# Local attention: value products of even and odd heads as two column tiles, one eviction per unit and engine

### What is the reference?

```python
s = jnp.einsum('bnqhgd,bnkhd->bnhgqk', qb, kk).astype(jnp.float32) * (hd ** -0.5)
s = jnp.where(valid[None, :, None, None], s, -jnp.inf)
m = jnp.maximum(jnp.max(s, axis=-1, keepdims=True), sink)
p = jnp.exp(s - m)
denom = jnp.sum(p, axis=-1, keepdims=True) + jnp.exp(sink - m)
o = jnp.einsum('bnhgqk,bnkhd->bnqhgd', (p / denom).astype(v.dtype), vv)
return o.reshape(bsz, seqlen, nh, hd)
```

### What does the change do?

The products of the two column ranges of `pT` are issued apart, each with 256 columns: that of the first range writes PSUM partitions 0 to 63, that of the second partitions 64 to 127, both into columns 0 to 255 of the same bank. A unit with two key blocks has four matmuls instead of two. ScalarE and VectorE each evict 128 partitions x 256 columns in one instruction instead of 64 x 256 in two.

```diff
--- before.py
+++ after.py
@@ -855,11 +855,8 @@
                     if u % 2 == 0 and u // 2 + 3 < KD:
                         high(u // 2 + 3)
                     act.wait_ge(pv_ok, u + 1)
-                    for odd in range(2):
-                        last = act.activation(ob[0][odd * HD:(odd + 1) * HD, 2 * h:2 * h + 2, n * P:(n + 1) * P],
-                                              ps[0:HD, PV, odd * W:(odd + 1) * W].rearrange("p (a b) -> p a b", a=2),
-                                              ACT.Copy)
-                    last.then_inc(ob_hi, 1)
+                    act.activation(ob[0][:, 2 * h:2 * h + 2, n * P:(n + 1) * P],
+                                   ps[:, PV, 0:W].rearrange("p (a b) -> p a b", a=2), ACT.Copy).then_inc(ob_hi, 1)
                     if u % 2 and u // 2 + 2 < KD:
                         keep(u // 2 + 2)
 
@@ -921,13 +918,9 @@
                     if u % 2 == 0 and u // 2 + 3 < KD:
                         low(u // 2 + 3)
                     dve.wait_ge(ob_hi, u + 1)
-                    for odd in range(2):
-                        rows = slice(odd * HD, (odd + 1) * HD)
-                        last = dve.tensor_tensor(ob[1][rows, 2 * h:2 * h + 2, n * P:(n + 1) * P],
-                                                 ps[0:HD, PV, odd * W:(odd + 1) * W].rearrange("p (a b) -> p a b", a=2),
-                                                 ob[0][rows, 2 * h:2 * h + 2, n * P:(n + 1) * P].bitcast(F32),
-                                                 ALU.subtract)
-                    last.then_inc(ob_lo, 1)
+                    dve.tensor_tensor(ob[1][:, 2 * h:2 * h + 2, n * P:(n + 1) * P],
+                                      ps[:, PV, 0:W].rearrange("p (a b) -> p a b", a=2),
+                                      ob[0][:, 2 * h:2 * h + 2, n * P:(n + 1) * P].bitcast(F32), ALU.subtract).then_inc(ob_lo, 1)
 
             @block.tensor
             def _(pe):
@@ -981,10 +974,11 @@
                     pe.wait_ge(pT_ok, u + 1)
                     if u:
                         pe.wait_ge(ob_lo, u)
-                    if n:
-                        pe.matmul(ps[0:HD, PV, :], v[:, h, n - 1, :], pT[:, b, 0, :], start=True, stop=False)
-                    pe.matmul(ps[0:HD, PV, :], v[:, h, n, :], pT[:, b, 1, :], start=(n == 0),
-                              stop=True).then_inc(pv_ok, 1)
+                    for half in range(0 if n else 1, 2):
+                        for odd in range(2):
+                            last = pe.matmul(ps[odd * HD:(odd + 1) * HD, PV, 0:W], v[:, h, n - 1 + half, :],
+                                             pT[:, b, half, odd * W:(odd + 1) * W], start=(half == 0 or n == 0), stop=(half == 1))
+                    last.then_inc(pv_ok, 1)
                     next(ahead, None)
                     next(ahead, None)
```

### Where does the old version spend its time?

The page is one execution under the profiler, slowest core; times in us unless marked ns, Lnnn a source line. Parts: engine busy times, 40 slices in busy tenths (PEclk is TensorE's granted clock), DMA queues, the critical chain, the costliest instruction groups (busy, mean ns, idle before and its releaser), DMA issues. The chain is left out here.

```text
span 2920.8 us, 38579 instructions
## 1 busy us (share of the span) xinstructions
PE 2797.0 (96%) x14122; PEld 2413.1 (83%) x14122; DVE 1834.5 (63%) x3319; ACT 1233.3 (42%) x2201; POOL 709.4 (24%) x480
## 2 busy tenths in 40 slices
PE   7999999999999999999999999899989989999999
PEld 5789568799999999997888888788778767888887
DVE  5435643469988999567888888645935554444442
ACT  4434652343337777223333333467436643222222
POOL 0013210023323334454332322044034430000000
PEclk8999999999999999999999999999999989999999
DMA  3211212444347999999999999577475331332232
GB/s 131 86 36 68 67 51 86 166 136 151 112 145 262 360 341 356 340 391 346 360 363 353 362 360 352 197 215 211 142 210 146 104 139 54 116 101 90 97 109 72
DMA packets 273355, 568.12 MB, mean 195 GB/s; under 512 B 46048, under 2 KB 162656, under 8 KB 263616
## 3 DMA queue, kind: packets, MB, share of 16 engines
q1 hardware_dynamic: 232960, 422.11, 43.3%
q0 software_dynamic: 36864, 134.23, 11.8%
q10 hardware_dynamic: 3392, 9.96, 1.0%
HBM read 482.18 MB, written 84.02 MB: 194 GB/s over the span
## 5 line engine op out<-in xcount | busy, mean ns | idle before, releaser
L44 PE MATMUL gla_to_pe_ps<-hh,pe_uh 128*128 128x384 f32 x1024 | 349.0, 341 | 12.9 <-DVE pe_ul L1727 6.8
L45 PE MATMUL gla_to_pe_ps<-hl,pe_uh 128*128 128x384 f32 x1024 | 343.8, 336 | 0.0
L46 PE MATMUL gla_to_pe_ps<-hh,pe_ul 128*128 128x384 f32 x1024 | 343.8, 336 | 0.0
L44 PE MATMUL gla_to_pe_ps<-pe_vh,pe_whi 128*128 128x512 f32 x768 | 300.4, 391 | 4.3 <-DVE pe_vl L1880 4.3
L46 PE MATMUL gla_to_pe_ps<-pe_vh,pe_wlo 128*128 128x512 f32 x768 | 299.9, 391 | 0.0
L45 PE MATMUL gla_to_pe_ps<-pe_vl,pe_whi 128*128 128x512 f32 x768 | 299.8, 390 | 0.0
L1705 POOL DMA_INDIRECT pe_gu<-in_u_rows,pe_urow x128 | 200.4, 1566 | 274.5 <-DVE pe_gu L1841 261.5
L1715 POOL DMA_INDIRECT pe_gv<-in_v_w,pe_vrow x128 | 159.2, 1243 | 330.4 <-DVE pe_acc L1850 304.6
L44 PEld LDWEIGHTS gla_to_pe_ps<-hh,pe_uh 128*128 128x128 f32 x1024 | 193.5, 189 | 14.6 <-issue 14.4
L45 PEld LDWEIGHTS gla_to_pe_ps<-hl,pe_uh 128*128 128x128 f32 x1024 | 193.4, 189 | 0.3
L1648 ACT ACTIVATE pe_whi<-pe_hw 128x768 fp32r<-128x768 f32 x64 | 54.2, 847 | 330.0 <-PE gla_to_pe_ps L46 254.1
(11 more groups left out here) (608 smaller groups left out, 6912.0 us busy)
## 6 DMA issues: line engine op xcount, KB each, us to landing
pe_first_u<-in_u_w SPq DMA_DIRECT2D x128, 512.0 KB, 6.0
pe_v_raw<-in_v_w SPq DMA_DIRECT2D x128, 512.0 KB, 8.2
hidden_scratch<-pe_hs SPq DMA_DIRECT2D x64, 384.0 KB, 7.6
gate_scratch<-pe_stage SPq DMA_DIRECT2D x48, 512.0 KB, 9.9
pe_hw<-hidden_scratch SPq DMA_DIRECT2D x64, 384.0 KB, 4.9
pe_gate<-gate_scratch SPq DMA_DIRECT2D x64, 384.0 KB, 5.7
gf_raw<-in_gdn_w SPq DMA_DIRECT2D x16, 1024.0 KB, 7.5
sc_first_raw<-in_sc_w SPq DMA_DIRECT2D x16, 1024.0 KB, 4.9
```

Source lines behind the costliest of these rows:

```text
L44: pe.matmul(out, lh, rh, start=start, stop=False)
L45: pe.matmul(out, lh, rl, start=False, stop=False)
L46: return pe.matmul(out, ll, rh, start=False, stop=stop)
```

### What were the times without the change?

| | |
|---|---|
| median of 3 runs | 2924.97 us (2920.23 to 2926.94) |
| span of the profiled execution | 2920.8 us |
| PE busy | 2797.0 us (96%) |
| DVE busy | 1834.5 us (63%) |
| ACT busy | 1233.3 us (42%) |
| mean granted TensorE clock | 0.982 |

### Did it help?

The edit saved 0.57% of the run time.

The changed kernel takes 2906.32 us (median of 5 runs, 2905.13 to 2909.89) against 2922.56 us before (5 runs): ratio 0.9943, 95% interval 0.9932 to 0.9953, so 13.7 to 19.9 us less, 16.2 by the medians. The forecast was 2915.0 us with a range from 2909 to 2925. The forecast started from 2924.97 us, the median of the 3 runs known then; with two more runs the kernel before stands at 2922.56 us.

What follows compares the result with a forecast made beforehand. TensorE was taken to bound the kernel between about 304 and 400 us; savings of 8.7 us in value products plus 0.8 and 0.4 in evictions made about 10 us less, 2915.0 us, range 2909 to 2925.

Steps and rivals of the forecast that it cites:

- TensorE (PE) binds, and what it saves is the span's: Attention, about 304 to 400 us: PE limits, other engines have room, so PE's saving of 8.7 us shortens the span.
- The cost of the products on two tiles: Attention's value products: 1.22 us per full unit instead of 1.86, 0.70 per short one instead of 0.95, saving 8.7 us.
- The evictions: End of the attention: one instruction per engine instead of two saves 0.8 us after the last unit, 0.4 just before.
- The rest of the program: Code outside the attention: the prediction gave it no term, so no change in time.
- full overlap: Value products in the attention: the two column tiles overlap completely, giving 2912 us; no chance of its own stated.
- The strongest counter-case: Value products: no tile overlap, weight loads exposed, PE loses about 8 us, ending at 2932 us; slower was given 0.04.

### Why was the prediction right in direction and too small?

**Main cause, shown.** The two 256-column halves of each value product now run at the same time on two column tiles of TensorE, which is the engine that sets the length of the attention. A unit with two key blocks takes 1.01 instead of 1.86 us of TensorE and one with a single block 0.58 instead of 1.00, together 12 x 0.85 + 4 x 0.42 = 11.9 us, and the attention went from 105.67 to 93.61 us. With the same instructions put on one tile a unit took 1.87 us and the attention 104.84 us; with every product computed twice on two tiles it took 104.75 us again. Of the measured 16.2 us this explains 12.

**TensorE (PE) binds, and what it saves is the span's.** Right in the attention. From 330 to 380 us PE was busy for all 50.00 us after the change as before, with DVE at 32.90 and ACT at 34.95 us, and only one new wait of 0.5 us appeared.

**The cost of the products on two tiles.** This step failed in size. The prediction took 1.22 us per full unit and 0.70 per short one, because the order alternates the tiles only after two instructions and the weight loads double. Both reasons were wrong: with all four instructions of one tile ahead of those of the other, the worst order for strict sequence, a unit took 1.02 us, and the split with its doubled loads on one tile took 1.87 us where it had been 1.86. The overlap is full: by an estimate from 1.87 and 1.01 us, four pairs of about 0.22 us and 0.15 us to start. The term was 8.7 us and measured 11.9. The attention scores, which run on half of the array's rows, already stood in the trace with eight instructions of 256 columns in 1.07 us. That was the right row to go by as it stood; the prediction placed itself above it without a row that said so. It also took a short unit before as 0.95 us, half of a long one, where the trace has 1.00 (391.86 to 392.86 us).

**The evictions.** One instruction per engine in place of two was to save 0.8 us behind the last unit and 0.4 us in the units just ahead of it. The first is right: TensorE's wait ahead of the next stage went from 2.15 to 1.36 us. The second did not come: the one wait there for VectorE's low part of an output was 0.77 us before and 0.76 after, and a wait of 0.49 us for GpSimd is new. With the evictions alone cut in two again the attention was 0.86 us longer.

**The rest of the program.** This step failed too: the prediction left the code outside the attention unchanged, at nothing and without a reason, and by the medians it gave some 4 us more (16.2 less 12.06). In the profiled executions TensorE was idle there for 90.1 us both before and after the change, and the same 12320 matmuls took 2422.0 us before and 2418.0 after, at a mean granted clock of 0.98 and 0.99. So these 4 us are shorter matmuls and not shorter waits, and they go with the clock. That the change brought this about is not shown. Single executions of this untouched code took from 2503.8 to 2517.5 us, and one and the same kernel, with each product split on one tile, took 2927.52 us at a mean granted clock of 0.980 and 2915.02 us at 0.986. The change and the four variants of it all came out lower than their attention explains, by 1 to 4 us, with intervals of 2.5 to 5 us to each side. The split on one tile showed 4 us of it with an attention as long as before, which would need neither the tiles nor the earlier end; but it was measured against a series of the kernel before with a median of 2925.06 us, where the two other series had 2922.56 and 2922.72, and against those it is under 2 us. The cause stays open.

**The size of the miss.** Between the forecast of 2915.0 us and the measured 2906.3 lie 8.7 us: 2.4 because the forecast started from 2924.97 us where the kernel before measured 2922.56 with two more runs, 2.2 in the attention (12.06 instead of 9.9) and some 4.2 in the rest. The attention alone would have left the time in the range of 2909 to 2925 us: 2912.9 us from the first starting point, 2910.5 from the second. The prediction had named full overlap, with 2912 us, as a case and had not taken it.

**The strongest counter-case**, no overlap and each smaller product paying for its weight load, did not come: the loads run beside the products even on one tile, where four more of them made 1.87 us of 1.86.

### What carries over to other kernels?

Where TensorE binds a stage and a product fills only 64 output partitions, try its columns split over two column tiles: the same instructions in the same stage went from 1.87 us to 1.01 and 1.02 us, in the two orders of the tiles that were run, and the evictions halved as well, since 128 partitions took no longer than 64. When a row of the profile already shows such a shape at work, take its duration and do not add a margin for fears that no row supports. In a program whose untouched part varies by several microseconds from one execution to the next, judge a small change by the length of its own stage, compare stages that began at the same clock, and for the rest look at busy and idle time apart before giving a cause. Here they showed that the last 4 us were not in any wait.

### What did the runs show of the hardware?

- Float32 matmuls on two column tiles ran fully side by side although both wrote the same PSUM bank, on different partitions: 1.01 us for eight instructions against 1.87 us on one tile.
- With all four instructions of one tile ahead of the four of the other in the program, a matmul started ahead of three that stood before it (two under way 10 ns after the first start, 1.02 us per unit).
- Four more weight loads in a unit, eight instead of four, on one tile, added 0.01 us (1.87 against 1.86 us).
- Evictions of 64 x 256 took 0.38 us each on ScalarE and 0.42 us on VectorE, and those of 128 x 256 took 0.38 and 0.42 us.
- The same code in the same place met a granted clock of 0.62, 0.81 or 1.00 in its first 9 us, in the six profiled executions; a start of the attention at a granted clock of 0.66 instead of 1.00 in its first 5 us went with 0.8 to 0.9 us more (105.67 against 104.84 us, 93.61 against 92.71 us).
- The same 12320 matmuls kept TensorE busy for 2422.0 us in one execution and 2418.0 in another, with 90.1 us idle in both.
